# The first two tiles of the output projection taken by column halves, and the last head's store split between two engines

## The chip, the cores and the metric

The kernel runs on one core of a Trainium2 chip. The time is the device time of one execution in microseconds (us); the median of three runs is given, and one more execution was taken by the profiler. Engines are named as in the profile: PE (TensorE; PEld is its weight load), DVE (VectorE), ACT (ScalarE), POOL (GpSimd) and SP (SyncE, which issues the DMAs).

## The reference, cut to what matters

A two-layer encoder step over 1152 tokens (1024 of a prompt, 128 of running streams), width 1024, 16 heads of 64. Each layer is attention, an output projection that is added to the residual, and a SwiGLU feed-forward part (FFN). The place of this change is the line between attention and projection, once for each layer:

```
h = h + merge_heads(attention(q, k, v, ...)) @ w_out     # 1152x1024 @ 1024x1024
h = h + (silu(gate) * up) @ w_down                       # gate, up = rms_norm(h) @ w_gate_up
```

All of it is float32. The kernel gets that precision from products of split numbers: a matrix is written as a high part plus a low part, and one product is three matmuls (high·high, high·low, low·high).

## The kernel before

The program is a row of blocks, and each block ends in a barrier of all five engines; at its end the semaphores are cleared. Four of the blocks matter: `attention_block` named fox and then `out_ffn_block` named ffn0 for the first layer, and the same pair named band and ffn1 for the second. There is no scheduler: the order on each engine is the order in which the code writes the instructions, and engines wait for each other by semaphores.

**End of attention.** `attention_block` takes the heads one after another. The result of a head, 64 rows of twice (a high and a low half, `u`) 1152 tokens, lies in `att[hd % 2]` in SBUF. DVE fills it in five groups of columns: `out(g)`, lines L1292 and L1288. For the last head (15) the group of tiles 0 and 1, columns 0 to 255, comes first. `store_head` on SP (L1071) waits until all five groups are there and sends the two halves to `attn_turned` in DRAM. The block's last act is SP's wait for these stores (L1094), and only then does the barrier open. The output projection's weights `next_w` come in two halves of columns, of 2 MB each: `wraw[0]` early, `wraw[1]` before the last head's store (L1091).

**Projection.** `out_ffn_block` takes nine token tiles of 128 tokens. For tile number `n`:

- SP `fetch(n)` loads the tile from `attn_turned` into `att_raw` in two DMAs, high and low half (L1831), a ring of `RAW = 3`.
- POOL `sums_spread(n)` spreads the reciprocal row sums to `rows` (L1976), and adds the two halves of `att_raw` (L1982, two instructions of 128x512).
- PE `spread_sums(n)` turns `rows` with 8 transposes (L2518).
- DVE `att_scale(n)` multiplies by them (L2211, two instructions), ACT `att_high(n)` makes the high part (L2026), DVE `att_low(n)` the low one (L2218, two instructions, semaphore `al_ready`).
- PE `project(n)` makes 2 halves of columns x 8 chunks x 3 matmuls = 48 matmuls of 128x512 (L215 to L217).
- DVE `first_residual(n)` adds the result to `h` (L2224). ACT `squares` (L2034) and POOL `rsqrt` (L1916, L1919) prepare the norm, DVE `scaled` applies it (L2235), and PE `turn` transposes the normed tile (L2544) two tiles later, before `project`.

The weights have to be split first: ACT `out_high` (L2020) and DVE `out_low` (L2203), 16 instructions of 128x512 each, 8 for each half of columns. `project(0)` waits for them chunk by chunk. On DVE they stand in one row with the work of tiles 0 and 1, and `att_low(1)` comes after all 16. PE's row is: spread 0, spread 1, project 0, spread 2, project 1, spread 3, turn of tile 0, project 2, and so on.

**FFN.** It follows in the same block: weights of one of 22 blocks `f` are split by `w_high`, `w_low` (L2074, L2273) into a ring of nine places, inputs by `x_high`, `x_low` (L2059, L2267), and PE's 14 products of a block (7 for each of two groups of columns) are summed by DVE in `sums_of` (L2286 to L2306). PE may only reuse a bank when DVE's sum of three products before is done.

Of the kernel before, what the change touches and what calls it, by code (L numbers as in the profile page):

```python
# [22 lines left out]
P = 128  # L23
# [831 lines left out]

def load_sums(sp, negcum, hd, ncb, ncs, loaded):
# [9 lines left out]
def attention_block(nc, name, ident, ks_d, qh_d, ql_d, v_parts, out_d, sums, next_w, first, cq=None, negcum=None,  # L866
# [85 lines left out]
    with Phase(nc, name) as ph:  # L952
# [86 lines left out]
        with nc.Block() as block:  # L1039
            @block.sync  # L1040
            def _(sp):
# [25 lines left out]

                def store_head(hd):
# [8 lines left out]
                sp.dma_start(next_w[0][0][:], next_w[0][1]).then_inc(next_w[0][2], 16)  # L1077
                for hd in range(HEADS):
# [130 lines left out]
            def _(act):  # L1209
# [24 lines left out]
                for s in STEPS:  # L1234
# [5 lines left out]
                    if begun_at(s) is not None:  # L1240
                        begun(begun_at(s))

# [251 lines left out]
def out_ffn_block(nc, name, h, h_d, hid_d, wt_d, ident, half, att_d, sums, first_w, g_ap, wgu, wdn, final=None,  # L1494
# [25 lines left out]

    BLOCKS_AT = {4: (0,), 5: (1,), 6: (2, 3), 7: (4,), 8: (5,), 9: (6,)}
# [15 lines left out]
    SUMS_AT = (6, 8, 10, 12)  # L1537
# [48 lines left out]
    with Phase(nc, name) as ph:  # L1586
# [33 lines left out]
        att_raw = [take(f"ar{i}", [P, 2, KC, P], place=raw_at + 8 * KC * P * i) for i in range(RAW)]  # L1620
# [75 lines left out]
        hx_in = [ph.sem(f"hx_in{i}") for i in range(len(XG))]  # L1696
# [51 lines left out]

        def hidden_of(s):
# [37 lines left out]
        with nc.Block() as block:  # L1787
            @block.sync
            def _(sp):
# [4 lines left out]
                def load_hidden(g):  # L1794
# [3 lines left out]
                    for u, cols in ((0, slice(0, HALF)), (1, slice(WC, HALF))):  # L1798
                        sp.dma_start(place[:, f0 - at_f:f1 - at_f, u, cols],
                                     hid_d[f0:f1, :, u, cols].rearrange("c p n -> p c n")).then_inc(hx_in[g], 16)  # L1800
# [33 lines left out]
                for n in range(RAW):  # L1834
# [77 lines left out]
            def _(pool):  # L1912
# [57 lines left out]
                def sums_spread(n):  # L1970

                    if n == 0:
                        pool.wait_ge(inv_ready, 1)
# [42 lines left out]
            def _(act):  # L2016
                def out_high(half_, c):
                    if c == 0:
                        act.wait_ge(wo_in[half_], 16)
# [16 lines left out]
                def evacuate(t):  # L2036

                    act.wait_ge(turned, 2 * turn_of[t] + 2)
                    if turn_of[t] == EARLY:
# [57 lines left out]
                def hidden_high(s):  # L2097
                    p, c = product_of(s), s % FC
                    if p in (1, 2):
                        act.wait_ge(hx_in[group(XG, c if p == 1 else FC + c)], 32)  # L2100
# [25 lines left out]
                for half_ in range(2):  # L2126
                    for c in range(KC):
                        out_high(half_, c)
                        if half_ == 0 and c == KC - 1:
# [20 lines left out]
                for x, (p, y) in enumerate(events_of(0)):  # L2150
# [9 lines left out]
                    if x >= NB + 2:  # L2160
                        w_high(1, x - NB - 2)
                for f in range(1, FT):
                    for x, (p, y) in enumerate(events_of(f)):
                        if f == 1 and x < 2:
                            w_high(1, NB - 2 + x)
# [34 lines left out]
            def _(dve):  # L2200
                def out_low(half_, c):
                    dve.wait_ge(woh_ready, KC * half_ + c + 1)
                    dve.tensor_tensor(wo_low[half_][:, c, :], wo_raw[half_][:, c, :], f32(wo_high[half_][:, c, :]),  # L2203
                                      ALU.subtract).then_inc(wol_ready, 1)

# [113 lines left out]
                def third_x(c):  # L2319
                    dve.wait_ge(hx_in[group(XG, c)], 32)  # L2320
# [85 lines left out]
                dve.reciprocal(inv[:], sums[:]).then_inc(inv_ready, 1)  # L2406
                for half_ in range(2):
                    for c in range(KC):
                        if half_ == 0 and c == KC - 3:
                            att_scale(0)  # L2410
                        out_low(half_, c)
                        if half_ == 0 and c == KC - 2:
# [396 lines left out]
```

## Time and profile before

| what | value |
|---|---|
| median of three runs | 3000.46 us (2999.12 to 3003.96) |
| the profiled execution, its own time | 3002.69 us |
| its span, first to last instruction | 3000.6 us |
| PE busy | 2871.4 us, 96% of the span |
| DVE, ACT, POOL busy | 57%, 39%, 31% |
| mean granted TensorE clock | 0.98 of full speed |

PE is busy nearly all the time, so some 130 us of its idle time are all that an edit of order can win. A granted clock of 1.0 is 2.4 GHz, 0.5 is 1.2 GHz. What counts is where PE is idle and what ended each wait.

### The profile page before, as it was taken

Reading aid. Unit: us, or ns where it says so; the run is one execution under the profiler, and the core shown is the slowest. Engines: PE = TensorE matmul, PEld = TensorE weight load, DVE = VectorE, ACT = ScalarE, POOL = GpSimd, SP = SyncE. Lnnn points to the kernel's source line nnn. Section 1 sums busy time; section 2 is a strip of 40 time slices with the busy share of each in tenths; the row PEclk is TensorE's granted clock in tenths of the full one; section 3 lists DMA queues with packets and bytes.
Section 4 is the critical chain, followed back from the end, with each engine's and each line's share of the span. In section 5 each row is a group of like instructions: output and inputs, shape, how many; then the busy total and the mean of one; then the engine's idle time right before and its main releaser. Section 6 shows DMA issues by size and latency. Waiting matters only on the chain. (4 is left out here: it accounts for less than half of the span.)

```text
span 3000.6 us, 48211 instructions
## 1 busy us (share of the span) xinstructions
PE 2871.4 (96%) x17796; PEld 2634.1 (88%) x17796; DVE 1703.8 (57%) x3250; ACT 1184.4 (39%) x2564; POOL 929.3 (31%) x1170
## 2 busy tenths in 40 slices
PE   8999999979899999999989999999798999999998
PEld 7997788868899999988878898888688999999887
DVE  3222288875656665557742222888567666555676
ACT  4123277752422322244433312777233222223444
POOL 1000288844344545400000000432344545442001
PEclk9999899989999999999999999999899999999999
DMA  4679677744465542265226885876432554325543
GB/s 147 197 227 256 199 240 259 247 139 131 163 209 164 182 127 75 86 217 176 85 81 178 240 263 179 293 257 217 139 113 72 173 179 151 102 67 168 184 137 113
DMA packets 429304, 512.43 MB, mean 171 GB/s; under 512 B 40160, under 2 KB 304384, under 8 KB 424848
## 3 DMA queue, kind: packets, MB, share of 16 engines
q1 hardware_dynamic: 429072, 509.36, 54.0%
q8 instruction: 143, 2.34, 0.3%
q14 instruction: 89, 0.73, 0.1%
HBM read 334.13 MB, written 188.87 MB: 174 GB/s over the span
## 5 line engine op out<-in xcount | busy, mean ns | idle before, releaser
L215 PE MATMUL ffn_bank<-ffn_x,ffn_w 128*128 128x320 f32 (+1 forms) x2464 | 737.2, 299 | 18.9 <-DVE ffn_p L2294 6.5
L216 PE MATMUL ffn_bank<-ffn_x,ffn_w 128*128 128x320 f32 (+1 forms) x2464 | 735.1, 298 | 0.0
L217 PE MATMUL ffn_bank<-ffn_x,ffn_w 128*128 128x320 f32 (+1 forms) x2464 | 735.0, 298 | 0.0
L215 PEld LDWEIGHTS ffn_bank<-ffn_x,ffn_w 128*128 128x128 f32 x2464 | 472.8, 192 | 21.0 <-issue 14.0
L216 PEld LDWEIGHTS ffn_bank<-ffn_x,ffn_w 128*128 128x128 f32 x2464 | 473.3, 192 | 0.1
L217 PEld LDWEIGHTS ffn_bank<-ffn_x,ffn_w 128*128 128x128 f32 x2464 | 472.9, 192 | 0.0
L215 PE MATMUL ffn_bank<-ffn_dw,ffn_dx 128*128 128x512 f32 x704 | 274.4, 390 | 2.2 <-DVE ffn_dx L2376 2.2
L216 PE MATMUL ffn_bank<-ffn_dw,ffn_dx 128*128 128x512 f32 x704 | 274.1, 389 | 0.0
L217 PE MATMUL ffn_bank<-ffn_dw,ffn_dx 128*128 128x512 f32 x704 | 274.0, 389 | 0.0
L2091 ACT ACTIVATE ffn_u<-ffn_u 128x256 f32<-128x256 f32 x88 | 39.2, 445 | 407.3 <-DVE ffn_u L2306 407.3
L1962 POOL TENSOR_TENSOR ffn_s<-ffn_s,ffn_p 128x256 f32<-128x256 f32 x88 | 87.9, 999 | 357.6 <-DVE ffn_p L2303 357.6
L2273 DVE TENSOR_TENSOR ffn_w<-ffn_raw,ffn_w 128x512 fp32r<-128x512 f32 x132 | 122.4, 927 | 101.6 <-ACT ffn_w L2074 101.6
L215 PEld LDWEIGHTS ffn_bank<-ffn_dw,ffn_dx 128*128 128x128 f32 x704 | 132.2, 188 | 31.1 <-issue 3.7
L217 PEld LDWEIGHTS ffn_bank<-ffn_dw,ffn_dx 128*128 128x128 f32 x704 | 132.2, 188 | 27.5
L216 PEld LDWEIGHTS ffn_bank<-ffn_dw,ffn_dx 128*128 128x128 f32 x704 | 132.2, 188 | 26.9
L2273 DVE TENSOR_TENSOR ffn_w<-ffn_wr,ffn_w 128x512 fp32r<-128x512 f32 x132 | 110.9, 840 | 68.0 <-ACT ffn_w L2074 68.0
L1176 POOL TENSOR_SCALAR_AFFINE_SELECT band_toe<-band_toe 128x64 f32<-128x64 f32 x32 | 6.9, 238 | 410.0 <-POOLq L88 288.3
L1278 DVE CUSTOM_DVE_ANT_0 fox_pr<-fox_score,fox_bias 128x1024 f32<-128x1024 f32 (+7 forms) x128 | 95.8, 748 | 53.4 <-POOL fox_bias L1139 49.2
L215 PE MATMUL ffn_bank<-ffn_woh,ffn_a 128*128 128x512 f32 x288 | 115.3, 400 | 6.8 <-DVE ffn_a L2218 6.8
L2110 ACT ACTIVATE ffn_dx<-ffn_hxa 128x576 fp32r<-128x576 f32 (+2 forms) x142 | 68.7, 516 | 130.0 <-PE ffn_bank L217 130.0
L2370 DVE TENSOR_TENSOR ffn_dw<-ffn_dr,ffn_dw 128x512 fp32r<-128x512 f32 x154 | 105.4, 685 | 21.9 <-ACT ffn_dw L2095 21.9
L1231 ACT ACTIVATE fox_pr<-fox_pr,fox_mneg 128x1024 f32<-128x1024 f32 (+5 forms) x144 | 107.3, 745 | 21.5 <-DVE fox_mneg L1278 20.1
(294 smaller groups left out, 7033.9 us busy)
## 6 DMA issues: line engine op xcount, KB each, us to landing
ffn_raw<-in_w_gate_up SPq DMA_DIRECT2D x88, 512.0 KB, 5.9
ffn_tw<-in_w_down SPq DMA_DIRECT2D x88, 256.0 KB, 3.6
down_sums<-ffn_tw SPq DMA_DIRECT2D x88, 256.0 KB, 2.8
ffn_dr<-down_sums SPq DMA_DIRECT2D x88, 256.0 KB, 2.6
ffn_ar<-attn_turned SPq DMA_DIRECT2D x36, 512.0 KB, 5.4
fox_ks<-k_split SPq DMA_DIRECT2D x16, 1088.0 KB, 5.0
band_ks<-k_split SPq DMA_DIRECT2D x16, 1088.0 KB, 5.1
ffn_dr<-in_w_down SPq DMA_DIRECT2D x66, 256.0 KB, 2.9
```

Of the source, the lines that this page charges most:

```text
L215: pe.matmul(out, xh, wh, start=first, stop=False, skip_group_check=joined)
L216: pe.matmul(out, xh, wl, start=False, stop=False, skip_group_check=joined)
L217: return pe.matmul(out, xl, wh, start=False, stop=last, skip_group_check=joined)
L1176: last = pool.affine_select(out=toe[b][:, cols], in_=toe[b][:, cols], compare_op=ALU.is_ge, fill=NEG, base=base, pattern=[[0, HD]], channe ...
L1231: act.activation(ring(pr, n), ring(pr, n), ACT.Exp, bias=mneg[:, s:s + 1], scale=-1.0, accum_out=sums[:, i, hd:hd + 1]).then_inc(exp_done, 1)
L1278: dve.tensor_tensor_reduce(out=out, in0=scores, in1=b, scale=-1.0, scalar=BIG, op0=ALU.add, op1=ALU.min, accum_out=mneg[:, s:s + 1]).then_ ...
L1962: pool.tensor_tensor(out=s0[f % 2][:, cols], in0=s0[f % 2][:, cols], in1=p1[:, cols], op=ALU.mult).then_inc(hid0_done, 1)
L2091: act.activation(u2[:, cols], u2[:, cols], ACT.Silu).then_inc(s1_done, 1)
L2110: last = act.activation(xs[s % XS][:, 0, cols], src, ACT.Copy)
L2273: dve.tensor_tensor(ring(k, 1), src, f32(ring(k, 0)), ALU.subtract).then_inc(wl_ready, 1)
L2370: dve.tensor_tensor(ws[s % WS][:, 1, :], weight_source(s), f32(ws[s % WS][:, 0, :]), ALU.subtract).then_inc(dwl_ready, 1)
```

## The change

It touches the last head of attention, the first two tiles of the projection, and the start of the FFN, in both layers.

1. A new class `OutStart` holds two buffers for tiles 0 and 1 of the projection that outlive the barrier. As soon as the first group of columns of the last head is done, SP stores these 256 columns, waits for the two stores, and loads tiles 0 and 1 (four DMAs), still within attention. The other 896 columns are stored by ACT, at the end of its work in attention. No engine waits for them at the block's end; SP waits before it fetches tile 2 (and ACT before its first `evacuate`).
2. `wraw[1]` is loaded in two parts of 1 MB, the first earlier, the second after the tile loads.
3. The adds of the two halves go from POOL to DVE (`att_add`), for all nine tiles.
4. The reciprocals are taken in two instructions, tiles 0 and 1 first; DVE's row for tiles 0 and 1 is rearranged.
5. PE takes tiles 0 and 1 by halves of columns: first half of tile 0, spread 2, first half of tile 1, then the second halves.
6. In the FFN's first block the split of the second block's weights begins earlier (`NEXT_AT`), `w_low(0, ROOM)` stands before `second_difference`, and the sums of down weights stand later (`SUMS_AT`). Some load semaphores are joined.

```diff
+class OutStart:
+    def load(self, sp):
+        for n in range(self.TILES):
+            for u in range(2):
+                sp.dma_start(self.raw[n][:, u], self.att_d[u, :, n * P:(n + 1) * P].rearrange("(c p) n -> p c n", p=P)
+                             ).then_inc(self.att_in[n], 16)
+    def all_stored(self, eng):
+        eng.wait_ge(self.late_stored, 32)
...
+                def store_first_tiles():
+                    hd, cols = HEADS - 1, slice(0, then.TILES * P)
+                    sp.wait_ge(o_done, GH * hd + 1)
+                    for u in range(2):
+                        sp.dma_start(out_d[u, hd * HD:(hd + 1) * HD, cols], att[hd % 2][u * HD:(u + 1) * HD, cols]
+                                     ).then_inc(then.first_stored, 16)
...
+                    sp.wait_ge(then.first_stored, 32)
+                    then.load(sp)
...
-                    if hd == HEADS - 1:
+                    if hd == HEADS - 2:
                         sp.wait_ge(vl_done, VP * HEADS)
-                        sp.wait_ge(pv_done, values_through(HEADS - 2))
-                        sp.dma_start(next_w[1][0][:], next_w[1][1]).then_inc(next_w[1][2], 16)
-                    store_head(hd)
-                for b in range(2):
-                    sp.wait_ge(att_stored[b], 16 * HEADS)
+                        load_next(1, slice(0, KC // 2))
+                    if hd < HEADS - 1:
+                        store_head(hd)
+                store_first_tiles()
+                sp.wait_ge(pv_done, values_through(HEADS - 2))
+                load_next(2, slice(KC // 2, KC))
...
+                hd, cols = HEADS - 1, slice(then.TILES * P, TOK)
+                act.wait_ge(o_done, GH * HEADS)
+                for u in range(2):
+                    act.dma_start(out_d[u, hd * HD:(hd + 1) * HD, cols], att[hd % 2][u * HD:(u + 1) * HD, cols]
+                                  ).then_inc(then.late_stored, 16)
...
+    NEXT_AT = {5: 0, NB: 1, **{x: x - NB for x in range(NB + 2, 2 * NB)}}
-    SUMS_AT = (6, 8, 10, 12)
+    SUMS_AT = (8, 10, 12, 13)
...
-                    x = att_raw[n % RAW]
-                    pool.wait_ge(att_in[n % RAW], 32 * (n // RAW + 1))
-                    for half_ in range(2):
-                        part = slice(4 * half_, 4 * half_ + 4)
-                        pool.tensor_tensor(out=x[:, 0, part], in0=x[:, 0, part], in1=x[:, 1, part], op=ALU.add
-                                           ).then_inc(added, 1)
...
                     if x == NT - EARLY - 1:
+                        w_low(0, ROOM)
                         second_difference()
-                        w_low(0, ROOM)
                         fourth_difference()
...
                 for n in range(NT):
-                    if n + 1 < NT:
+                    if n + 1 < NT and n != 1:
                         spread_sums(n + 1)
                     if 0 <= n - 2 < EARLY:
                         turn(TILES[n - 2])
-                    project(n)
+                    if n == 0:
+                        project(0, (0,))
+                        spread_sums(2)
+                    elif n == 1:
+                        project(1, (0,))
+                        project(0, (1,))
+                        project(1, (1,))
+                    else:
+                        project(n)
```

DVE's row at the start of the projection in the first layer, before the change (`wol0`, `wol1` are the low parts of the weights' two halves, `ar0`, `ar1` the raw tiles, `a0`, `a1` the split tiles):

```order
L2406 RECIPROCAL ffn0_inv_9408<-all_sums 128x144
L2203 TENSOR_TENSOR ffn0_wol0_9391<-first_out_w,ffn0_woh0_9393 128x512 x5
L2211 TENSOR_TENSOR ffn0_ar0_9401<-ffn0_bank,ffn0_ar0_9401 128x512 x2
L2203 TENSOR_TENSOR ffn0_wol0_9391<-first_out_w,ffn0_woh0_9393 128x512 x2
L2218 TENSOR_TENSOR ffn0_a0_9404<-ffn0_ar0_9401,ffn0_a0_9404 128x512 x2
L2203 TENSOR_TENSOR ffn0_wol0_9391<-first_out_w,ffn0_woh0_9393 128x512
L2203 TENSOR_TENSOR ffn0_wol1_9392<-first_w1_3347,ffn0_woh1_9394 128x512 x2
L2211 TENSOR_TENSOR ffn0_ar1_9402<-ffn0_bank,ffn0_ar1_9402 128x512 x2
L2203 TENSOR_TENSOR ffn0_wol1_9392<-first_w1_3347,ffn0_woh1_9394 128x512 x6
L2218 TENSOR_TENSOR ffn0_a1_9405<-ffn0_ar1_9402,ffn0_a1_9405 128x512 x2
```

The split tile 0 needs seven weight pieces before it, tile 1 all sixteen. The same stretch after the change, from the first adds on (`fox_then_att0`, `att1` are the new buffers of the raw tiles; a short reciprocal of 128x32 stands ahead of these rows):

```order
L2270 TENSOR_TENSOR fox_then_att0_3347<-fox_then_att0_3347 128x512 x2
L2260 TENSOR_TENSOR ffn0_wol0_9406<-first_out_w,ffn0_woh0_9408 128x512 x2
L2277 TENSOR_TENSOR fox_then_att0_3347<-ffn0_bank,fox_then_att0_3347 128x512 x2
L2260 TENSOR_TENSOR ffn0_wol0_9406<-first_out_w,ffn0_woh0_9408 128x512
L2284 TENSOR_TENSOR ffn0_a0_9417<-fox_then_att0_3347,ffn0_a0_9417 128x512 x2
L2260 TENSOR_TENSOR ffn0_wol0_9406<-first_out_w,ffn0_woh0_9408 128x512
L2473 RECIPROCAL ffn0_inv_9421<-all_sums 128x112
L2260 TENSOR_TENSOR ffn0_wol0_9406<-first_out_w,ffn0_woh0_9408 128x512 x4
L2260 TENSOR_TENSOR ffn0_wol1_9407<-first_w1_3349,ffn0_woh1_9409 128x512 x2
L2270 TENSOR_TENSOR fox_then_att1_3348<-fox_then_att1_3348 128x512 x2
L2277 TENSOR_TENSOR fox_then_att1_3348<-ffn0_bank,fox_then_att1_3348 128x512 x2
L2260 TENSOR_TENSOR ffn0_wol1_9407<-first_w1_3349,ffn0_woh1_9409 128x512 x6
```

The split tile 0 now needs three weight pieces, and the adds stand in DVE's row; the split of tile 1 (L2284, two instructions) still follows behind the last six pieces. PE's row after the change at the same place, one row for each first matmul of a run of 24 (`woh0`, `woh1` are the high parts of the weights' halves; two rows of the 8 transposes of spread 0 and 1 stand ahead):

```order
L215 MATMUL ffn0_bank<-ffn0_woh0_9408,ffn0_a0_9417 128x512
...
L2590 MATMUL ffn0_bank<-all_ident,ffn0_rows_9420 128x128 x8
L215 MATMUL ffn0_bank<-ffn0_woh0_9408,ffn0_a1_9418 128x512
...
L215 MATMUL ffn0_bank<-ffn0_woh1_9409,ffn0_a0_9417 128x512
...
L215 MATMUL ffn0_bank<-ffn0_woh1_9409,ffn0_a1_9418 128x512
```

Tile 1 (`a1`) comes second here, behind 24 matmuls; before the change it came behind the 48 of tile 0.

## Rows read from the trace of the kernel before

**Rows 1.** The page, busy time of each engine: us, share of the span, instructions.

```profile
PE 2871.4 (96%) x17796; PEld 2634.1 (88%) x17796; DVE 1703.8 (57%) x3250; ACT 1184.4 (39%) x2564; POOL 929.3 (31%) x1170
```

**Rows 2.** Waits of PE, 600 to 900 us: total us, times, longest.

```profile
PE ffn_bank L2518 <- POOL ffn_rows L1976: 13.2, 2, 8.1
...
PE ffn_bank L215 <- DVE ffn_a L2218: 3.4, 1, 3.4
PE ffn_bank L215 <- DVE ffn_p L2294: 3.3, 1, 3.3
PE ffn_bank L215 <- issue: 2.8, 1, 2.8
```

**Rows 3.** Timeline of PE, first layer: start, length, instruction, idle before it.

```profile
651.13 1.97 PE L2518 MATMUL ffn_bank<-all_ident,ffn_rows 128*128 128x128 f32 x8 [5.11 <-POOL ffn_rows L1976]
656.48 0.79 PE L215 MATMUL ffn_bank<-ffn_woh,ffn_a 128*128 128x512 f32 x1 [3.38 <-DVE ffn_a L2218]
...
669.29 1.03 PE L2518 MATMUL ffn_bank<-all_ident,ffn_rows 128*128 128x128 f32 x8
670.08 0.48 PE L215 MATMUL ffn_bank<-ffn_woh,ffn_a 128*128 128x512 f32 x1
...
681.08 1.03 PE L2518 MATMUL ffn_bank<-all_ident,ffn_rows 128*128 128x128 f32 x8
...
682.74 0.48 PE L215 MATMUL ffn_bank<-ffn_woh,ffn_a 128*128 128x512 f32 x1
```

**Rows 4.** Timeline of PE, second layer: first matmul of the third tile.

```profile
2153.68 0.48 PE L215 MATMUL ffn_bank<-ffn_woh,ffn_a 128*128 128x512 f32 x1
```

**Rows 5.** Timeline and waits of SP at the end of attention, both layers.

```profile
636.48 1.08 SPq L1071 DMA_DIRECT2D attn_turned<-fox_att  x2
641.47 7.85 SPq L1831 DMA_DIRECT2D ffn_ar<-attn_turned  x6
...
645.59 3.73 SPq L1831 DMA_DIRECT2D ffn_ar<-attn_turned  x2
...
2106.18 1.08 SPq L1071 DMA_DIRECT2D attn_turned<-band_att  x2
2111.19 8.84 SPq L1831 DMA_DIRECT2D ffn_ar<-attn_turned  x6
...
SPq L1094 <- DMA attn_turned<-fox_att: 2.9, 1, 2.9
```

**Rows 6.** Timeline of DVE: last head's first groups, start of the projection.

```profile
628.28 0.42 DVE L1292 COPY fox_att<-fox_op 128x256 f32<-128x256 f32 x1
2098.34 0.42 DVE L1292 COPY band_att<-band_op 128x256 f32<-128x256 f32 x1
...
641.51 1.05 DVE L2406 RECIPROCAL ffn_inv<-all_sums 128x144 f32<-128x144 f32 x1 [5.05 <-PEq L88]
...
643.03 1.52 DVE L2203 TENSOR_TENSOR ffn_wol<-first_out_w,ffn_woh 128x512 fp32r<-128x512 f32 x1
...
661.52 3.69 DVE L2203 TENSOR_TENSOR ffn_wol<-first_w,ffn_woh 128x512 fp32r<-128x512 f32 x6
```

**Rows 7.** Timeline of POOL at the start of the projection.

```profile
642.63 1.37 POOL L1976 COPY ffn_rows<-ffn_inv 128x1024 f32<-128x1024 f32 x1 [20.30 <-DVE ffn_inv L2406]
647.61 2.48 POOL L1982 TENSOR_TENSOR ffn_ar<-ffn_ar 128x512 f32<-128x512 f32 x2 [3.62 <-DMA ffn_ar<-attn_turned]
```

**Rows 8.** Timelines behind the first projected tile (DVE, POOL) and steady (DVE).

```profile
674.63 1.97 DVE L2235 SCALAR_TENSOR_TENSOR ffn_xn<-all_h,ffn_rs,ffn_g 128x1024 f32<-128x1024 f32 x1 [1.33 <-POOL ffn_rs L1919]
...
674.48 1.04 POOL L1976 COPY ffn_rows<-ffn_inv 128x1024 f32<-128x1024 f32 x1
...
681.27 1.22 DVE L2224 TENSOR_TENSOR all_h<-ffn_bank,all_h 128x1024 f32<-128x1024 f32 x1 [4.68 <-PE ffn_bank L217]
```

**Rows 9.** Windows of 1 us: length, PE busy, PEclk, DMA share, GB/s.

```profile
639.00:640.00 1.00, 0.00 (x0) 0.92 0.85 295
660.00:661.00 1.00, 1.00 (x5) 0.84 0.00 0
786.00:787.00 1.00, 1.00 (x9) 0.80 1.25 526
```

More of the change, by code:

```diff
@@ L863, in load_sums, with attention_block @@
     sp.dma_start(ncs[:, P:], negcum[hd:hd + 1, (KT - 1) * P:].to_broadcast([P, P])).then_inc(loaded, 16)
-def attention_block(nc, name, ident, ks_d, qh_d, ql_d, v_parts, out_d, sums, next_w, first, cq=None, negcum=None,
+def attention_block(nc, name, ident, ks_d, qh_d, ql_d, v_parts, out_d, sums, next_w, first, then, cq=None, negcum=None,
                     toep=None):
@@ L1491, in __init__, with out_ffn_block @@
         self.squared, self.mean_ready, self.rs_ready = ph.sem("squared"), ph.sem("mean_ready"), ph.sem("rs_ready")
-def out_ffn_block(nc, name, h, h_d, hid_d, wt_d, ident, half, att_d, sums, first_w, g_ap, wgu, wdn, final=None,
+def out_ffn_block(nc, name, h, h_d, hid_d, wt_d, ident, half, att_d, sums, first_w, start, g_ap, wgu, wdn, final=None,
                   keep=None, distances=None, stored_before=None):
@@ L1618, in out_ffn_block @@
         raw_at = at[0]
-        att_raw = [take(f"ar{i}", [P, 2, KC, P], place=raw_at + 8 * KC * P * i) for i in range(RAW)]
+        att_raw = start.raw + [take(f"ar{i}", [P, 2, KC, P], place=raw_at + 8 * KC * P * i)
+                               for i in range(start.TILES, RAW)]
+        assert raw_at == start.AT
         att = [take(f"a{i}", [P, 2, KC, P], F32R) for i in range(RAW)]
@@ L1695, in out_ffn_block @@
         dw_in = [ph.sem(f"dw_in{i}") for i in range(WS)]
-        hx_in = [ph.sem(f"hx_in{i}") for i in range(len(XG))]
+        hx_in = [ph.sem(f"hx_in{i}") for i in range(len(XG) - 2)]
         hy_in = [ph.sem(f"hy_in{i}") for i in range(FC)]
@@ L1747, in hidden_part, with hidden_in @@
             return hx[0][:, f, u, :] if f < 12 else hx[1][:, f - 12, u, :]
+        def hidden_in(f):
+            g = group(XG, f)
+            return (hx_in[g], 32) if g < 8 else (hx_in[g // 2 + 4], 64)
         def hidden_of(s):
@@ L1832, in fetch @@
                             "(c p) n -> p c n", p=P)).then_inc(att_in[n % RAW], 16)
-                for n in range(RAW):
+                start.all_stored(sp)
+                for n in range(start.TILES, RAW):
                     fetch(n)
@@ L2038, in evacuate @@
                     act.wait_ge(turned, 2 * turn_of[t] + 2)
+                    if turn_of[t] == 0:
+                        start.all_stored(act)
                     if turn_of[t] == EARLY:
@@ L2204, in out_low, with att_add @@
                                       ALU.subtract).then_inc(wol_ready, 1)
+                def att_add(n):
+                    if n < start.TILES:
+                        dve.wait_ge(start.att_in[n], 32)
+                    else:
+                        dve.wait_ge(att_in[n % RAW], 32 * (n // RAW + (n % RAW >= start.TILES)))
+                    for half_ in range(2):
+                        part, other = (att_raw[n % RAW][:, u, 4 * half_:4 * half_ + 4, :] for u in range(2))
+                        dve.tensor_tensor(part, part, other, ALU.add).then_inc(added, 1)
                 def att_scale(n):
@@ L2319, in third_x @@
                 def third_x(c):
-                    dve.wait_ge(hx_in[group(XG, c)], 32)
+                    dve.wait_ge(*hidden_in(c))
                     dve.wait_ge(hy_in[c // 2], 32)
@@ L2525, in project @@
                     x = att[n % RAW]
-                    for half_ in range(2):
+                    for half_ in halves:
                         for c in range(KC):
```

84 lines of the change are left out of this document (56 added, 28 removed).

## The prediction

> **What bounds the kernel.** The busy times come first: PE works 96% of the span and every other engine at most 57% [rows 1], so an edit of order can win only where PE stands idle. PE's waits in the stretch of the first projection show where that is [rows 2]: 13.2 us behind POOL's spread rows, 3.4 us behind `att_low`, then 3.3 and 2.8 us where the FFN begins. PE's timeline puts the first two into a picture [rows 3]: transposes at 651.13, first product at 656.48, third tile at 682.74. SP's timeline shows what stands ahead [rows 5]: the last store goes out at 636.48 (1.08 us), SP waits 2.9 us for it, and the projection's first instruction follows at 641.47, its loads the next. Call that moment T0 (641.47; 2111.19 in the second layer). The third tile starts at T0+41.3 and T0+42.5 [rows 3, 4]. From there on PE's row is as before, so everything ahead is settled in two numbers a layer: how much earlier T0 comes, and the third tile's distance from T0.
>
> **T0.** DVE copies the first group of the last head at 628.28 (0.42 us) and 2098.34 [rows 6]. SP then issues two smaller stores; I take the 1.08 and 2.9 us that the whole stores took [rows 5], though they carry 256 columns of 1152: landed at about 632.8 and 2102.8. Four tile loads follow. Six took 7.85 us to issue, the last two 3.73 [rows 5], so four take 4.1; the half weight load behind them I put at half of 3.73, 1.9. SP is through at 638.8 and 2108.8. Before, it was through at 636.48+1.08+2.9 = 640.46, and by the same sum at 2110.16. The gain is 1.7 and 1.4; I take 1.9 and 1.6, since the smaller stores should land a little sooner: **-3.5**. Its bounds: ACT issues its own two stores behind DVE's last group, at 636.5, and nobody waits for them to land. If SP is through earlier than ACT, T0 is bound by 636.48+1.08 = 637.56 and the gain is 2.9 a layer, 5.8. If ACT's issue stands behind the tile loads on the same DMA engines, it is 0. I choose the middle because SP's row of issues is the longer one by the rows.
>
> The Trainium skill ("DMA: Bandwidth & Descriptors", section "Issuing engines are not separate DMA queues") speaks for the bound at 0: DMAs of different issuing engines run on the same 16 engines and interleave, and only sequencer time is saved. No row here shows a DMA issued by ACT; by it the sum would be 3.5 higher.
>
> **From T0 to the second tile's split.** DVE sets it. Before the change PE's first product had to wait for the tile's load, landed at 647.61 [rows 7], and for seven weight pieces; now the tile is there at T0 and three pieces do. The first product comes at about T0+6.5, 8 us earlier against T0. But the first half of tile 0 is 24 matmuls only, and tile 1 needs DVE's whole row: 16 weight pieces, four adds, four scalings and three lows up to the first half of `att_low(1)`, 27 instructions of 0.61 (3.69/6, [rows 6]) = 16.5 us, and reciprocals 1.05 [rows 6] in two, with 0.15 for the second start: 1.2. POOL's three row copies in this time each hold a DVE instruction by 0.91: one took 1.52 beside the copy of 1.37 against 0.61 [rows 6, 7]: 2.7. Sum T0+20.4. The adds have not vanished, they stand in this row: two of tile 0 cost POOL 2.48 [rows 7], on DVE 1.2.
>
> Here the Trainium skill ("SBUF — State Buffer", section "SBUF: two separate sides") says that DVE and GpSimd share a port pair as an exclusive lock for a whole instruction. The 1.52 agrees. By it a copy would hold DVE its full 1.04 to 1.37 us [rows 7, 8], and the row would end 0.4 to 1.4 us later a layer.
>
> PE by then: 24 matmuls that begin cold end at about T0+14.5 (48 took 669.29-656.48 = 12.8 us from cold, 11.0 warm [rows 3]; the cold half is some 7, with waits for pieces 8), spread 2 takes 0.83 to 1.97 more. So PE is idle for about 4 us up to T0+20.4. **The old wait for the load comes back as a wait for `att_low(1)`.**
>
> **From the second tile to the third.** 48 matmuls (tile 1's first half, tile 0's second) take 11.0 us warm (670.08 to 681.08, [rows 3]): tile 0 is complete at T0+31.4. Then first residual, adds, scaling, lows and `scaled` stand in DVE's row. Before, `scaled` began at 674.63 [rows 8], 5.3 behind 669.29; the two adds (1.2) now stand ahead of it, it takes 1.97, and the transposes 0.83 (681.08 to 682.74 are two sets, [rows 3]): 9.3. PE alone needs 5.5 for the last half and 1.66, so it waits 2 us more here. Third tile at **T0+40.7 warm**: -0.6 and -1.8 against before.
>
> But a gap of 4 us costs clock. While PE stood idle at the block's end, the granted clock left full speed in the microsecond at 639 (0.92, [rows 9]); behind the FFN's 2.8 us stall [rows 2] it fell too (0.80 at 786, [rows 9]); from the cold start at 656.48 it came back in the microsecond at 660 (0.84). Half speed for 4 us costs about 2 us: T0+42.7, +1.4 and +0.2 against before: **+1.6** in both layers. I take this, because the gap is longer than 2.8 us and what stands ahead of it ran cold already for most of its length.
>
> **The seven later tiles** I cost at nothing: before the first residual DVE is idle 4.68 us in the steady state [rows 8], which covers 1.2. Without that cover it is 1.2 a tile. POOL loses 2.48 a tile, and nobody waits for POOL there.
>
> **FFN's start.** `w_low(0, ROOM)` now stands ahead of `second_difference`, so the stall of 2.8 us may end sooner, yet the next product waits for an `x_low` behind both, in the same place as before: 0. Weight pieces of the next block stand ahead of the sum L2294 that ended the 3.3 us wait [rows 2]: between 0 (DVE catches up in its idle time) and 1.2 a layer (two pieces of 0.61); I take 0.15, as they mostly fall where DVE waits: **+0.3**. The later places of the down weights' sums and the joined semaphores move work that is awaited blocks later: 0. The loads of tile 2 start behind the two stores instead of at T0, and have over 30 us.
>
> **Sum:** -3.5 + 1.6 + 0.3 = -1.6 on the profiled execution's 3002.69: 3001.1. The median of the runs lies 2.2 below that execution, at 3000.46, so I forecast **2998.9**. 0.2% is 6 us, about what can be told from no change.
>
> **The rivals.**
> - *The clock stays up* through the gap, or DVE's row is shorter than 20.4: the +1.6 becomes -2.4, 4 us better: 2994.9; with T0 bound by ACT (5.8 for 3.5) 2992.6. For it: PE does transposes within the gap. Against: the fall behind 2.8 us. 0.17.
> - *The next block's weight pieces stand on the path* with 1.2 a layer: 2.1 more than taken: 3001.0. For it: DVE does end PE's waits there. 0.12.
> - *The block's end comes no earlier*, so that the change doesn't do what it says: ACT's stores issue late beside the tile loads, 3.5 lost: 3002.4. For it: two loads alone took 3.73 us to issue while the DMAs were busy. 0.12.
> - *The FFN's stalls really go*: 2.8+3.3 a layer, 12.2 in all: 2986.7. For it: DVE ends the 3.3 us wait, and its row there is in a new order. Against: the `x_low` that comes next keeps its place. 0.09.
> - *Slower: the adds on DVE come to lie on the path* of the seven later tiles, 1.2 x 14 = 16.8: 3015.7. It decides once DVE's 4.68 us of idle time a tile is used up, for instance if the chain residual, adds, scaling, `scaled`, `turn` is longer than PE's tile of 11 us. Against: that much idle is far from 1.2. 0.05.
> - The forecast, no change that can be told: 0.45.
>
> **How the numbers follow.** The forecast's own range is 2996 to 3003: T0's gain 5.8 or 0 for 3.5, and up to 2.1 in the FFN. The range of 8 in 10 runs from 2990, which takes in the clock's rival with ACT's bound and some of a half of the FFN's, to 3004.5, with the third rival and a port lock of up to 2.1 in it. Left out are the FFN's full stalls, 0.09, the slower one, 0.05, and some 0.05 of tails. Faster by over 0.2% (below 2994.5): half of the clock's rival and its better bound, the FFN's, and tails: 0.24. Slower (above 3006.5): the slower rival and tails: 0.08. Same: 0.68.
>
> **What the profile after would show.** T0 at about 639.6 in the first layer. PE's first product 6.5 behind it, and then a wait of some 4 us for `att_low` ahead of tile 1's first matmul, at T0+20.4; the granted clock below 1 right behind it. The third tile at T0+42.7 with a wait of some 2 us for `scaled` or the turned tile ahead. In the FFN's first block the stalls of about 2.8 and 3.3 us still there. The forecast is wrong if PE meets no gap ahead of tile 1, if T0 moves by more than 3 us, if PE waits for `att_low` in the later tiles, or if a stall turns up at the FFN's start or further on that these rows don't have.

## The result and the profile after

The changed kernel takes **3007.22 us** (median of 10 runs, 3004.82 to 3009.30), the kernel before 3000.36 us (10 runs, 2995.73 to 3004.41): a ratio of 1.0022, 95% interval 1.0013 to 1.0031. It is slower, by 6.9 us; 1.6 us faster was forecast, and the time lies outside the range. The profiled execution of the changed kernel has a time of its own of 3004.82 us, the lowest of its runs, and that of before 3002.69, above its median: this pair is only 2.1 us apart, so times are taken from medians here and places from traces.

PE's waits in the first layer after the change, from 600 to 900 us (in total, times, longest), which answer to [rows 2]:

```profile
PE ffn_bank L2590 <- POOL ffn_rows L2039: 6.9, 2, 5.0
...
PE ffn_bank L215 <- DVE ffn_x L2333: 3.6, 2, 2.6
PE ffn_bank L215 <- DVE ffn_a L2284: 3.6, 1, 3.6
PE ffn_bank L215 <- DVE ffn_p L2360: 3.3, 1, 3.3
...
PE ffn_bank L215 <- issue: 1.2, 1, 1.2
```

The 13.2 us behind the rows have become 6.9, and 1.9 of them are new, at the third tile. The 3.4 for `att_low` (now L2284) are 3.6 again. The FFN's 2.8 and 3.3 are 1.2 and 3.3, and between them stand two waits for an input's low part (L2333), 2.6 and 1.0, where there was one of 0.85, and one for a sum (L2352), 1.2. PE's timeline shows where (start, length, instruction, idle time before it), to be held against [rows 3, 4]:

```profile
645.99 0.80 PE L215 MATMUL ffn_bank<-ffn_woh,ffn_a 128*128 128x512 f32 x1
...
654.24 1.16 PE L2590 MATMUL ffn_bank<-all_ident,ffn_rows 128*128 128x128 f32 x8 [1.06 <-DVE fox_then_att L2277]
658.96 0.50 PE L215 MATMUL ffn_bank<-ffn_woh,ffn_a 128*128 128x512 f32 x1 [3.55 <-DVE ffn_a L2284]
...
679.09 1.29 PE L2590 MATMUL ffn_bank<-all_ident,ffn_rows 128*128 128x128 f32 x8 [1.89 <-POOL ffn_rows L2039]
680.18 1.96 PE L2620 MATMUL ffn_bank<-all_ident,ffn_xn 128*128 128x128 f32 x8
681.79 0.78 PE L215 MATMUL ffn_bank<-ffn_woh,ffn_a 128*128 128x512 f32 x1
...
769.12 0.35 PE L215 MATMUL ffn_bank<-ffn_x,ffn_w 128*128 128x256 f32 x1 [0.69 <-DVE all_h L2290]
...
788.34 0.42 PE L215 MATMUL ffn_bank<-ffn_x,ffn_w 128*128 128x320 f32 x1 [2.61 <-DVE ffn_x L2333]
794.68 0.42 PE L215 MATMUL ffn_bank<-ffn_x,ffn_w 128*128 128x320 f32 x1 [1.02 <-DVE ffn_x L2333]
799.67 0.38 PE L215 MATMUL ffn_bank<-ffn_x,ffn_w 128*128 128x320 f32 x1 [1.21 <-DVE ffn_u L2352]
806.74 0.61 PE L215 MATMUL ffn_bank<-ffn_x,ffn_w 128*128 128x320 f32 x1 [3.27 <-DVE ffn_p L2360]
```

In the kernel before, the places that they are held against and that the rows ahead of the prediction don't have:

```profile
635.03 0.96 PE L1367 MATMUL fox_op<-fox_st,fox_vs 128*128 128x32 f32 x8
...
768.83 0.35 PE L215 MATMUL ffn_bank<-ffn_x,ffn_w 128*128 128x256 f32 x1 [0.25 <-DVE all_h L2224]
...
788.12 0.64 PE L215 MATMUL ffn_bank<-ffn_x,ffn_w 128*128 128x320 f32 x1 [0.85 <-DVE ffn_x L2267]
804.60 0.61 PE L215 MATMUL ffn_bank<-ffn_x,ffn_w 128*128 128x320 f32 x1 [3.27 <-DVE ffn_p L2294]
```

The first product comes 10.5 us earlier than before (656.48), and at the third tile 0.95 are left (681.79 against 682.74). The FFN's product that waits for the last residual is 0.3 late (769.12 against 768.83), the product behind its second stall 2.1 (806.74 against 804.60). Both layers show the same, so the program is cut here into three stretches between instructions that every version has: **S1** from the last group of attention matmuls (635.03 before, 2104.73 in the second layer) to the third tile's first product; **S2** from there to the FFN's product behind the last residual (768.83 before; it is the block's second product, and the expectations below call it the first); **S3** from there to the product behind the FFN's second stall (804.60 before). In us, first and second layer, from the timelines:

| kernel | S1 | S2 | S3 | median of runs, ratio to before |
|---|---|---|---|---|
| before | 47.7, 49.0 | 86.1, 86.2 | 35.8, 35.8 | 3000.36 |
| before, second profile | 47.5, 47.9 | 86.1, 86.1 | 35.7, 35.6 | 3003.03 (one run) |
| changed | 46.7, 47.6 | 87.3, 87.2 | 37.6, 37.6 | 3007.22, 1.0022 |
| changed, again | 47.4, 46.4 | 87.4, 87.4 | 37.6, 37.6 | 3005.04, 1.0012 |
| FFN's part undone | 47.8, 47.8 | 87.4, 87.3 | 35.3, 35.3 | 2998.18, 0.9993 |
| FFN's part alone | 48.6, 48.3 | 86.1, 85.9 | 37.6, 37.6 | 3002.69, 1.0005 |
| early pieces undone | 47.2, 47.1 | 87.5, 87.9 | 35.2, 35.2 | 2999.90, 0.9991 |
| one early piece | 47.3, 46.8 | 86.9, 86.9 | 36.3, 36.4 | 3000.59, 1.0002 |
| tile 1 early | 41.7, 40.5 | 86.9, 86.5 | 35.3, 35.3 | 2987.20, 0.9955 |
| tiles 1 and 2 early | 38.6, 39.3 | 86.5, 86.5 | 35.3, 35.3 | 2981.59, 0.9932 |
| and the sum first | 38.3, 38.2 | 86.5, 86.5 | 34.2, 33.7 | 2975.05, 0.9916 |
| and adds on POOL | 38.2, 38.2 | 85.9, 86.0 | 34.2, 33.5 | 2975.71, 0.9917 |

The runs were made on several chips. Each ratio is to the kernel before on the same chip, whose median lay between 3000.36 and 3002.12 us there, so times from different chips compare to within some 1.8 us only.

Two profiles of each, averaged, give for the change: S1 -0.5 and -1.4, S2 +1.2 and +1.1, S3 +1.9 and +1.9, in all +4.3 us. That is near the control's 4.7 (3005.04 - 3000.38) and short of the 6.9. The spans of these four profiles are only 2.4 us apart, though (3003.1 and 3003.3 against 3000.6 and 3001.0): outside S1 to S3 the changed kernel's are 1.9 shorter. A fall of the clock behind the second stall, just after S3, accounts for that much: by the sum worked out below, it cost 2.8 to 3.0 us in each layer of the kernel before, and 1.4, 1.4, 1.4 and 3.1 in the changed one.

The block's end went as worked out. SP, ACT and DVE there, first the first layer, then the second:

```profile
628.75 1.08 SPq L1103 DMA_DIRECT2D attn_turned<-fox_att  x2
632.50 3.85 SPq L874 DMA_DIRECT2D fox_then_att<-attn_turned  x4
636.39 1.74 SPq L1095 DMA_DIRECT2D first_w<-in_w_a_out  x1
...
2106.58 2.85 SPq L1095 DMA_DIRECT2D second_w<-in_w_b_out  x1
...
636.51 1.14 ACTq L1294 DMA_DIRECT2D attn_turned<-fox_att  x2
...
2106.99 1.95 ACTq L1294 DMA_DIRECT2D attn_turned<-band_att  x2
...
639.16 0.35 DVE L2473 RECIPROCAL ffn_inv<-all_sums 128x32 f32<-128x32 f32 x1 [2.67 <-PEq L88]
```

SP is through at 636.39+1.74 = 638.13, ACT at 637.65, and T0 is 639.1 instead of 641.5; in the second layer DVE begins at 2110.45, 4.9 us behind the last attention matmuls instead of 6.5. SP's row is the longer one both times. In the second profile of the changed kernel it is in the first layer, and in the second layer the two end together (2110.74 and 2110.76).

### The profile page after: what moved, and what is told of

It is laid out like the page before. It is cut to its first block and busy times, and to the rows that moved or that the text cites. A ratio compares the mean times of both kernels' runs of the same rounds, so it can differ in the third digit from the quotient of the medians.

```text
span 3003.1 us, 48225 instructions
## 1 busy us (share of the span) xinstructions
PE 2871.3 (96%) x17796; PEld 2629.6 (88%) x17796; DVE 1756.0 (58%) x3288; ACT 1187.2 (40%) x2564; POOL 871.1 (29%) x1134
## 5 line engine op out<-in xcount | busy, mean ns | idle before, releaser
L2339 DVE TENSOR_TENSOR ffn_w<-ffn_raw,ffn_w 128x512 fp32r<-128x512 f32 x132 | 144.3, 1093 | 86.1 <-ACT ffn_w L2133 86.0
```

The source lines that it names most:

```text
L2339: dve.tensor_tensor(ring(k, 1), src, f32(ring(k, 0)), ALU.subtract).then_inc(wl_ready, 1)
```

## The experiments

**The changed kernel again**, as a control.

> The changed kernel once more, as a control. In the pair of profiles the changed one is only 2.5 us longer (3003.1 against 3000.6 of span), but the medians of ten runs are 6.9 us apart. Theory A (all of the loss is what the pair shows, two new waits in the FFN's first block, and the rest is scatter between executions): a ratio of about 1.001. Theory B (there is a further loss, which comes and goes with the execution and isn't in that pair): a ratio of 1.002 again, and this profile shows waits of PE that the first one has not, a few us in all.

3005.04 us (11 runs, 3000.74 to 3007.02) against 3000.38 (27 runs), a ratio of 1.0012 (1.0004 to 1.0021). The slowdown is there a second time, and smaller, as theory A has it. S2 and S3 repeat to 0.2 us, and no further wait turned up: theory B found nothing in this trace.

**The FFN's part undone**: next block's pieces (on ACT as here on DVE), `w_low(0, ROOM)` and the sums at their old places.

```diff
-                    if x in NEXT_AT:
-                        w_low(1, NEXT_AT[x])
+                    if x >= NB + 2:
+                        w_low(1, x - NB - 2)
...
+                        if f == 1 and x < 2:
+                            w_low(1, NB - 2 + x)
...
-                        w_low(0, ROOM)
                         second_difference()
+                        w_low(0, ROOM)
...
-    SUMS_AT = (8, 10, 12, 13)
+    SUMS_AT = (6, 8, 10, 12)
```

> The changed kernel with the FFN's first block as before: weight pieces of the next block, w_low(0, ROOM) and the sums of down weights at their old places. Theory A (the loss is the two weight pieces on DVE ahead of sums and inputs): the new waits of PE for the low part of the input (1.0 us) and for the sum at L2352 (1.2 us) are gone in both layers, the 2.8 and 3.3 us stalls are back; the time falls by 2.2 to 4.5 us against the change, to a ratio of 1.0000 to 1.0015. Theory C (the loss lies at the block's end and the projection, or in the second queue that issues stores): the ratio stays at 1.002.

2998.18 us, 6.9 less than the control on the same chip, and more than the 2.2 to 4.5 of theory A: a ratio of 0.9993 (0.9984 to 1.0002). S3 falls by 2.3 in each layer, which is 4.7 of the 6.9. PE's waits in the first layer's FFN block:

```profile
PE ffn_bank L215 <- DVE ffn_p L2362: 3.0, 1, 3.0
PE ffn_bank L215 <- issue: 2.8, 1, 2.8
...
PE ffn_bank L215 <- DVE ffn_x L2335: 1.1, 1, 1.1
```

The wait for the sum (L2352 of the changed kernel) is gone, as expected. The one of 1.1 for the low part of an input is not: it stands here too, where it was expected to go. So the length of a wait of PE is not the price of a piece; the stretch is.

**The FFN's part alone**, in the kernel before (the lines above the other way round).

> The kernel before with the FFN's part of the change alone. Theory A: slower by 2.2 to 4.5 us, a ratio of 1.0007 to 1.0015, with the waits of 1.0 and 1.2 us in each layer's first block. Theory C: no change, a ratio within 0.0005 of 1.

3002.69 us, 1.0005 (0.9996 to 1.0014), at the edge of theory C and below theory A: in the trace S3 is 37.6 in both layers, as in the changed kernel, 1.9 longer than before; in the times 2.3 us, which is not told from none.

**Tile 1's split early.** On DVE, and with the FFN's part undone:

```diff
-                        if half_ == 1 and c == 1:
+                        if half_ == 0 and c == KC - 1:
                             att_add(1)
                             att_scale(1)
-                att_low(1)
+                        if half_ == 1 and c == 1:
+                            att_low(1)
```

> As the run with the FFN undone, and the split of tile 1 (add, scaling, low) stands on DVE right behind the eight weight pieces of the first half of columns, so ahead of the last six pieces of the second. Theory A (DVE's row sets tile 1's start and nothing else is in the way): the wait of 3.55 us ahead of tile 1's first matmul falls below 0.6, the granted clock stays up behind it, and the third tile comes 3.5 to 6 us earlier against the projection's start, in each layer; 7 to 12 us off the run with the FFN undone, a ratio of 0.996 to 0.998. Rival: the chain behind the first residual (or the third tile's load) takes the wait over, and the third tile comes less than 2 us earlier.

2987.20 us (5 runs), 0.9955 (0.9943 to 0.9968), 11 us off the run with the FFN undone. PE in the first layer:

```profile
656.07 0.50 PE L215 MATMUL ffn_bank<-ffn_woh,ffn_a 128*128 128x512 f32 x1 [0.76 <-DVE ffn_a L2286]
```

The gap of 3.55 is 0.76 (1.15 in the second layer), not quite the 0.6 expected, the granted clock stays at 1.00 behind it, and S1 is 6.0 and 7.2 us shorter, more than the 3.5 to 6 expected. The rival fell. Ahead of the third tile PE waits 1.89 in both layers, as in the changed kernel, but the clock falls behind that wait in the first layer only. The second layer's row, and a window behind the wait in the first and in the second:

```profile
2137.38 1.09 PE L2595 MATMUL ffn_bank<-all_ident,ffn_rows 128*128 128x128 f32 x8 [1.89 <-POOL ffn_rows L2039]
...
676.00:679.00 3.00, 3.00 (x14) 0.62 1.06 337
2138.00:2141.00 3.00, 3.00 (x21) 1.00 1.10 328
```

**Early pieces undone**: the changed kernel with the pieces' places alone as in that diff (the lines of `NEXT_AT` and of `f == 1`); the new order of `w_low` and the later sums stay.

> The changed kernel with one thing undone: the split of the next FFN block's weights begins at its old place (NEXT_AT); w_low(0, ROOM) ahead of second_difference and the later sums of down weights stay. In the traces so far the stretch from the FFN's first product to the end of its second stall lasts 35.3 us without the FFN's part and 37.6 us with it, in both layers. Theory A1 (the two early weight pieces alone do it): 35.3 us here too, and the time of the run with the whole FFN part undone, a ratio of 0.9985 to 1.0003. Rival A2 (the new order of w_low and second_difference does it): 37.6 us stay, a ratio of 1.0012 to 1.0025.

2999.90 us, 0.9991 (0.9982 to 1.0000), S3 35.2 in both layers; the first one's two ends:

```profile
770.86 0.36 PE L215 MATMUL ffn_bank<-ffn_x,ffn_w 128*128 128x256 f32 x1 [0.70 <-DVE all_h L2292]
...
806.06 0.39 PE L215 MATMUL ffn_bank<-ffn_x,ffn_w 128*128 128x320 f32 x1 [2.98 <-DVE ffn_p L2362]
```

The early pieces alone made it longer; the new order of `w_low` ended the first stall 1.6 us sooner and gave nothing, since the next input (2.6 us of waiting in its trace) keeps its place.

**The kernel before again.**

> The kernel before once more, for a second profile. The first one's clock was low twice for 8 us in each layer's first FFN block, which cost PE 6 us a layer; runs with the same code there show 1.6 to 4.7. If that was chance, the stretches here differ from it, and the rest of the duration (without the clock's cost) is the same within 0.5 us; if the order around it makes it so, both layers show about 6 us again.

Less what the low clock cost in these blocks, the span is the same within 0.5 us, as expected (3001.0 - 12.0 against 3000.6 - 12.0); single stretches differ by up to 1.7. The windows of this trace in which the clock was low in the FFN's first block (length, PE busy, PEclk, DMA share, GB/s):

```profile
786.00:794.00 8.00, 7.29 (x33) 0.57 0.64 254
804.00:811.00 7.00, 6.00 (x25) 0.51 0.54 173
2258.00:2265.00 7.00, 6.48 (x27) 0.51 0.54 150
2275.00:2282.00 7.00, 5.73 (x24) 0.51 0.12 44
```

In each, busy time by the missing share of the clock is what it cost: 7.29 x 0.43 = 3.1 us, 2.9, 3.2 and 2.8. Here as in the first profile both falls came in both layers, at the same places: not chance in this kernel. With the FFN's part undone, the stretches around the second stall were at full clock:

```profile
803.00:811.00 8.00, 5.57 (x41) 1.00 0.57 198
...
2271.00:2281.00 10.00, 7.81 (x58) 1.00 0.16 61
```

and in the changed kernel's first profile the clock fell for a shorter time, 4 us, except behind the second layer's second stall (there too 4 us in its second profile):

```profile
789.00:793.00 4.00, 4.00 (x19) 0.57 0.61 262
806.00:810.00 4.00, 3.26 (x14) 0.57 0.43 131
...
2277.00:2285.00 8.00, 7.06 (x32) 0.57 0.19 66
```

The order in the FFN does not settle it alone: the runs with tile 1 early and with tiles 1 and 2 early (which follows) have the same code there as the run with the FFN's part undone, and in them the clock fell behind the second stall in both layers, at a cost of 1.7 us each. The window of the run with both tiles early, first layer:

```profile
797.00:801.00 4.00, 4.00 (x22) 0.57 0.59 191
```

**Tiles 1 and 2 early.** Besides tile 1, add, scaling and low of tile 2 ahead of the first residual on DVE:

```diff
+                    if n == 1:
+                        att_add(2)
+                        att_scale(2)
+                        att_low(2)
                     first_residual(n - 1)
-                    if n < NT - 1:
+                    if 1 < n < NT - 1:
```

> The run with tile 1's split early (and the FFN's part undone), and add, scaling and low of tile 2 stand on DVE ahead of the first residual instead of behind it, where DVE is idle for 7 us. Theory (DVE's row behind the first residual is the chain that the third tile waits for): the wait of 1.9 us ahead of the third tile falls below 0.5, the clock's fall behind it is gone in the first layer too, and the third tile comes 1.5 to 3.5 us earlier in each layer: 3 to 7 us off 2987.2, a ratio of 0.993 to 0.9945. Rival (the wait is POOL's and ACT's, whose rows of the sums and squares come as late as before): the third tile comes less than 0.7 us earlier.

2981.59 us, 0.9932 (0.9920 to 0.9944), 5.6 us off the run with tile 1 early (7.0 when each is held against the kernel before on its own chip). PE ahead of the third tile (first product at 673.93):

```profile
672.27 1.03 PE L2599 MATMUL ffn_bank<-all_ident,ffn_rows 128*128 128x128 f32 x8
673.14 1.04 PE L2629 MATMUL ffn_bank<-all_ident,ffn_xn 128*128 128x128 f32 x8
```

There is no wait left, the transposes take 1.03 and 1.04 where the changed kernel's took 1.29 and 1.96, and S1 is 3.2 us shorter in the first layer, 1.3 in the second, where the clock had not fallen in the run with tile 1 early (the 1.5 to 3.5 expected missed it by a little).

**One early piece**: the changed kernel with the piece at event 5 early, and the second at event 9.

```diff
-    NEXT_AT = {5: 0, NB: 1, **{x: x - NB for x in range(NB + 2, 2 * NB)}}
+    NEXT_AT = {5: 0, **{x: x - NB - 1 for x in range(NB + 2, 2 * NB)}}
```

> The changed kernel with only the first of the two early weight pieces (event 5) left early; the second goes from event 7 to event 9, and the others one event up. Theory A1 (each early piece costs where the instruction behind it on DVE is awaited): the wait of 1.2 us for the sum at L2352 is gone, that of 1.0 us for the low part of the input stays at 1.0 or a little more, and the stretch from the FFN's first product to the end of its second stall lasts 36.0 to 36.7 us, between the 35.3 without and the 37.6 with both. Rival (it is ACT's high parts, or the total of the pieces ahead of the second stall, that count): 37.6 as with both, or 35.3 as with none.

S3 is 36.3 and 36.4: the first piece costs 1.1, the second 1.3. The wait for the sum is gone, that of 1.0 for the input stays. The time is 3000.59, 1.0002 (0.9993 to 1.0011).

**The sum first.** On the run with both tiles early, the opposite of the change in the FFN's first block (on ACT the same):

```diff
-    BLOCKS_AT = {4: (0,), 5: (1,), 6: (2, 3), 7: (4,), 8: (5,), 9: (6,)}
+    BLOCKS_AT = {4: (0,), 5: (1,), 6: (2, 3), 7: (4,), 8: (5,), 10: (6,)}
...
-                    if x >= NB + 2:
-                        w_low(1, x - NB - 2)
+                    if x >= NB + 4:
+                        w_low(1, x - NB - 4)
...
-                        if f == 1 and x < 2:
-                            w_low(1, NB - 2 + x)
+                        if f == 1 and x < 4:
+                            w_low(1, NB - 4 + x)
```

> The run with tile 1 and tile 2 early, and in the FFN's first block the opposite of the change: the last input of its second group of columns is split one event later, and the next block's weight pieces two events later, so that on DVE the sum behind PE's second stall (3.0 us there) stands ahead of 2.3 us of an input's low part and 0.7 us of a piece. Theory A1 (what stands ahead of a sum on DVE is what PE's stall is made of): that stall falls from 3.0 below 0.8 us in both layers, the stretch falls from 35.3 to 32.3 to 33.3 us, and with the clock's fall behind it gone 4 to 9 us come off 2981.6: a ratio of 0.9905 to 0.992. Rival (the input is then late by as much, or the pieces are missed in the next block): the wait turns up at the product of that input or in the next block, and the time stays within 2 us.

2975.05 us, 0.9916 (0.9902 to 0.9929), 6.5 us off (5.3 by each chip's kernel before), and with the run that follows the fastest of all. PE's wait for an input in the first layer's block:

```profile
PE ffn_bank L215 <- DVE ffn_x L2335: 3.1, 2, 1.9
```

The stall behind the sum is gone, but S3 came down to 34.2 and 33.7 only, by 1.1 and 1.6 where 2 to 3 were expected: part of the wait is now one of up to 1.9 for the input that was split later. The rival was right in that. The rest of the gain fits the clock, which stayed at 1.00 behind that place in both layers where its falls had cost 1.7 us each; that the new order keeps it up is not shown, since it stayed up in the run with the FFN's part undone too.

**Adds on POOL** for tiles 3 to 8, on top of that.

> The last run (2975.05 us) with the adds of tiles 3 to 8 back on POOL; those of tiles 0 to 2 stay on DVE. Behind the third tile's first product the stretch up to the FFN's first product has lasted 86.1 us in the kernel before and 86.5 in the versions with the adds on DVE and no fall of the clock there. Theory (the adds cost only where DVE's row ends late, at the last tile's residual): the stretch falls to 86.0 to 86.2 us, PE's wait for the last residual from 0.7 to 0.3, 0.9 us in both layers, too little to be measured: 2973 to 2976. Rival (the adds lie on the path of each later tile): 1.2 us a tile, a stretch of 79 to 80 us, and some 14 us off the time, 2961.

2975.71 us, 0.9917 (0.9901 to 0.9934). S2 is 85.9 and 86.0: the adds on DVE cost 0.6 us a layer, at the last tile's residual (PE's wait of 0.70 for it is gone), and nothing in the tiles between: from the third tile to the FFN's very first product it is 83.4 us with the adds on DVE, with them on POOL, and in the kernel before.

## Why the prediction was wrong

**The block's end and the first two tiles were right.** T0 came 2.4 and 1.6 us earlier (2.1 and 2.7 in the second pair of profiles; forecast 1.9 and 1.6), the first product 6.9 behind it (6.5), tile 1's first matmul at 658.96, T0+19.8 (20.4), behind gaps of 1.06 and 3.55 (about 4), and the clock fell behind it. The windows of the changed kernel:

```profile
660.00:661.00 1.00, 1.00 (x4) 0.50 0.05 16
...
680.00:681.00 1.00, 1.00 (x6) 0.50 1.05 314
```

The third tile stands at 681.8, T0+42.7, as forecast, and in the second layer at 2153.1, again T0+42.7. S1 in all: -1.9 forecast, -1.9 measured as the mean of two pairs of profiles, which give -2.4 and -1.5. That the numbers agree to a tenth is luck: DVE's row up to tile 1 was 0.6 shorter than priced, and the transposes ahead of the third tile took 2.70 instead of 1.66 because the clock had fallen again. Of the two bounds for T0, that at 0 is out: ACT's issue took 1.14 and 1.95 us and was done first. The Trainium skill ("DMA: Bandwidth & Descriptors", "Issuing engines are not separate DMA queues") says that issuing on several engines saves only the sequencer's time of issue. This trace shows that saving, and whether nothing else is saved no run here shows: ACT's 1.14 ran beside SP's weight load of 1.74 us in the first layer, its 1.95 beside one of 2.85 in the second, and ended before it each time. So the saved time of issue was the gain at T0 and no argument for the bound at 0.

**A term was missing behind the third tile.** I saw the wait of 2 us ahead of it and priced its length alone. It is 1.89, and it ends with POOL's rows; `scaled`, which I had named, ends 1.1 later (680.11), when the second set of transposes begins. The clock fell a second time: 0.50 at 680, so the transposes and the first products behind it ran at 1.2 GHz, some 0.8 us of the cost behind the third tile's start, where the sum had nothing. The adds, which I had put at nothing as well, make PE wait 0.69 instead of 0.25 for the last residual, 0.4 more. Together S2 is 1.2 longer in each layer, 2.4 us. Where the wait is taken away (tiles 1 and 2 early) S2 is 86.5, and with the adds back on POOL 86.0. The fall does not follow from the wait's length: behind the same 1.89 the clock stayed up in one layer of the run with tile 1 early.

**The step that failed is the FFN's term: the early weight pieces, bounded by 0 and 1.2 us a layer and taken at 0.15 because DVE's idle time was to cover them.** S3 is 1.9 longer in each layer, so 3.8 where 0.3 was put, and outside its own bounds. It would be more but for the clock, whose fall inside S3 cost 3.0 before and 1.7 in the changed kernel; against the runs without the early pieces, where it cost 1.7 too, they cost 2.3 to 2.4. The sign that was named came true: stalls at the FFN's start that the rows don't have, 2.61, 1.02 and 1.21, and the stall of 2.8 became 1.2. DVE, POOL and ACT in the changed kernel's first layer:

```profile
789.93 1.22 DVE L2339 TENSOR_TENSOR ffn_w<-ffn_raw,ffn_w 128x512 fp32r<-128x512 f32 x1
791.08 0.41 DVE L2372 TENSOR_TENSOR ffn_u<-ffn_bank,ffn_u 128x256 f32<-128x256 f32 x1
793.13 4.29 DVE L2333 TENSOR_TENSOR ffn_x<-ffn_xraw,ffn_x 128x1280 fp32r<-128x1280 f32 x3 [1.65 <-ACT ffn_x L2118]
797.35 1.78 DVE L2339 TENSOR_TENSOR ffn_w<-ffn_wr,ffn_w 128x512 fp32r<-128x512 f32 x1
...
788.76 1.85 POOL L2025 TENSOR_TENSOR ffn_s<-ffn_s,ffn_p 128x256 f32<-128x256 f32 x1 [5.63 <-DVE ffn_p L2369]
...
796.78 1.79 POOL L2008 TENSOR_TENSOR ffn_wr<-ffn_raw 128x512 f32<-128x512 f32 x1 [4.03 <-PE ffn_bank L217]
...
791.52 0.42 ACT L2150 ACTIVATE ffn_u<-ffn_u 128x256 f32<-128x256 f32 x1 [4.35 <-DVE ffn_u L2372]
791.84 2.42 ACT L2118 ACTIVATE ffn_x<-ffn_xraw 128x1280 fp32r<-128x1280 f32 x2
```

Three things were misread. First, I priced a piece at 0.61, as it runs alone; beside a POOL instruction these two took 1.22 and 1.78. The Trainium skill ("SBUF — State Buffer", "SBUF: two separate sides") has the port pair that DVE and GpSimd share as an exclusive lock for a whole instruction, and this trace agrees: POOL's instruction of 796.78 ends at 798.57, and DVE's piece, begun at 797.35, ends at 799.13, 0.56 later, about the time that it takes alone; the other ends 0.54 behind POOL's 790.61. Second, I took DVE's idle time for a cover. But DVE is idle at 791.5 to 793.1 because it waits for ACT's high part, and ACT stands behind the activation that waits for DVE's sum, which stands behind the piece: the idle time moved back with the piece. Third, what PE waits for in S3 is this chain, not the sum L2294 (now L2360) alone; the two early pieces sit far ahead of the place for which I had costed them. That the pieces do it, and neither the order of `w_low` nor the sums, is shown by the runs with them undone (35.2) and with one of them (36.3). Every run moved the pieces on ACT and on DVE together; that DVE's are the ones on the path is read from the rows, where ACT is idle for 4.35 us up to 791.52 and again for 3.93 up to 801.36, each time behind its own piece and waiting for a sum of DVE.

**The rivals.** The weight pieces on the path were the right one; its chance was 0.12 and its price 2.1 us over mine, against 3.5 measured in S3. The clock did not stay up, T0 did not fail, the FFN's stalls did not go, and the adds do not lie on the path of the later tiles: 0.4 to 0.6 us a layer, not 8.4.

**What stays open.** S1 to S3 make 4.3 us, and the whole profiles 2.4. The two medians are 6.9 and, in the control, 4.7 us apart; what lies beyond could not be placed, since in the profiled pairs no other stretch was longer by more than two profiles of one kernel differ. Some of it is which executions were profiled: those of the kernel before lay 2.3 and 1.3 above their medians, those of the changed kernel 2.4 below and at its own. The clock's falls around the FFN's stalls, 1.4 to 3.2 us each, are large enough for such scatter, which is not shown to be theirs. They also hide the price when the FFN's part is put into the kernel before (S3 by 1.9 a layer, the time by 2.3): there, by the same sum over its windows, the falls cost 1.5 and 4.8 us a layer instead of the 6 of before. Why that kernel's falls last 7 to 8 us in both profiles and those of the other versions mostly 4 to 5 was not found.

## What to carry to other kernels

Before an instruction is moved to an earlier place on an engine, follow what stands behind it to the end of the loop it feeds, over the other engines: idle time that is itself a wait on that loop covers nothing. Price a moved instruction by its length beside what the neighbour engine runs at the new place, and a new wait of PE by its length and, as a risk, by the slow stretch that may follow (1.4 to 3.2 us each here, and not behind every such wait). An instruction that feeds the next product goes ahead of one that is wanted a block later: tile 1 and tile 2 early and the sum first, on the change with its FFN part undone, took 0.8% off the kernel before, where the change as it stood lost 0.2%.

## What the runs showed of the hardware

A short wait of PE can be followed by the lower clock level, but its length alone does not tell. Behind 1.89 us ahead of the third tile the clock fell to 0.50 in both layers and both profiles of the changed kernel and in the first layer of the run with tile 1 early, and stayed at 1.00 in that run's second layer. Behind the 3.0 us of the FFN's second stall it stayed at 1.00 in both layers of the run with the FFN's part undone, and fell to 0.5 in both layers of the run with tiles 1 and 2 early, which has the same code there. What decides it was not found.

And a DVE piece of 128x512 with two inputs in SBUF that starts while POOL runs an instruction ended 0.54 to 0.56 us behind POOL's end, so the length that the trace gives it (1.22, 1.78) says when POOL ended rather than how much work it has (0.61).
